# A three-layer transformer block on one core: evictions, the first row maximum and weight residues at the end of an input projection in another order, score banks rotated, compressed probabilities transposed one step later

## The chip, the core and the metric

The kernel runs on one core of a Trainium2 chip. Five engines work side by side, each through its own instructions in order: TensorE (PE) multiplies matrices into PSUM, an accumulator memory of eight banks of 128 x 512 fp32; VectorE (DVE) and ScalarE (ACT) read PSUM and work on SBUF; GpSimd (POOL) does little here; SyncE (SP) issues the DMAs. They wait for each other through semaphores, which instructions raise when they are done. The metric is the device time of one execution in microseconds. The kernel was timed three times; the median counts.

## What is computed

Two layers (a pooling mixer or latent attention, each with a SwiGLU network) are followed by a third with a wide input projection. Only this last part is touched:

```python
xn = _rmsnorm(h, norm_mix[i])
u = xn @ w_in[i]
(a_b, a_c, a_h, a_z, n_q, n_kc, n_vc, n_ks, n_vs, n_kw, n_vw, n_g, n_z,
 d_q, d_k, d_v, d_z) = jnp.split(u, split_points, axis=-1)
y_a = a_b * _short_conv(a_c * a_h, conv_w[i], conv_b[i]) * jax.nn.silu(a_z)
y_b = _nsa(...) * jax.nn.silu(n_z)      # compressed, selected and window attention, 6 heads
y_c = _dilated_mixer(...) * jax.nn.silu(d_z)
h = h + jnp.concatenate([y_a, y_b, y_c], axis=-1) @ w_out[i]
```

In `_nsa` each query block has a masked softmax over compressed keys and two masked softmaxes over plain keys (with 512 tokens every block of 64 keys is selected), each weighted by a gate, and their values are added up. All is fp32; there are 512 tokens and a model width of 1024.

## The kernel before

**Triples.** PE multiplies fp32 in three passes. Each operand is kept as a high part (fp32r) and a residue, and `triple` (L1731 to L1733) adds high x high, high x residue and residue x high. For a weight unit (128 x 2048 values, 1 MB), SP loads it to `w_raw`, ACT makes the high part `w_hi` (`split_hi`, L640), and DVE makes the residue `w_lo` (`split_lo`, L1090), in one instruction or in three thirds of 768, 640 and 640 columns. There are two buffers of each, so SP loads unit n when the residue of unit n - 2 is made (L519), and ACT splits it when PE is through with unit n - 2.

**The input projection** has 33 tiles of 128 output columns, `t` = 0 to 32; unit j of its weights holds tiles 2j and 2j + 1. A tile is 24 matmuls of 512 columns. Tiles 0 to 20 run in `w_in`, into banks `t % 4`; DVE then evicts each (`u_free`, L1495) with a multiplication by the norm's factor. PE starts tile t when tile t - 4 is evicted and the residue of unit t // 2 is made. After every odd tile DVE makes the residue of unit t // 2 + 2. Around the tiles lie smaller steps:

- Tiles 13 to 16 are keys and values. Keys are split by ACT (L889) and DVE (L1509). Value tiles 14 and 16 are transposed by PE after the next tile's matmuls (L2040), once they are evicted; their high part (L899) and residue (L1514) follow.
- After tiles 12 and 13 (raw keys and values for compression) DVE builds windows (L1408, four instructions each). After tile 15 and the value transposes PE multiplies them (64 small matmuls, L1991), and L1996 and L2000 follow after tile 16.
- During tiles 18 and 19 PE also computes the compressed scores (L2013). At t = 19 DVE masks them, takes the maximum and subtracts it (L1421 to L1426). At t = 20 ACT loads the table of the exponential (L859) and applies it (L861), and DVE sums, divides and applies the gate (L1429 to L1439). The result, in `squares`, is the compressed probabilities.
- Tiles 18 to 20 are gates; ACT applies silu to each after its eviction (L879).

**The attention steps** (`nsa`) follow: 48 steps s, one for each head, branch and query block; the blocks go from four key blocks (512 columns) down to one (128). PE's order in a step is scores into a bank of the three 0 to 2 (L2066, the mask L2068), from s = 3 on the turning (four to one transposes into bank 5 or 6, L2080) of the probabilities of step s - 3, a quarter of a projection tile from tile 21 on (`project`, into bank 3 or 4), and from s = 5 on the values (L2092, L2094). DVE takes the row maximum (L1554), divides by the row sum of the step before (L1560, L1563), and makes the residue of the turned block of four steps before (L1569). ACT makes the exponential (L917) and the high part of the turned block of three steps before (L934). In step 2 PE transposes the compressed probabilities into banks 7 and 6 (L2122); in step 3 ACT copies them (L951) and DVE makes their residue (L1587). The turning of block 1, in step 4, goes to bank 6 and waits for that residue.

The order on each engine is the order of the code; nothing is scheduled. The functions, with the lines of the profile:

Of the kernel before, what the change touches and what calls it, by code (L numbers as in the profile page):

```python
# [17 lines left out]
ALU = mybir.AluOpType  # L18
ACT = mybir.ActivationFunctionType
# [54 lines left out]
def program(nc, a, out):  # L74
    ctx = ExitStack()
    with ctx:
# [5 lines left out]
        def sem(name):  # L82
            if name not in sems:
                sems[name] = ctx.enter_context(nc.semaphore(name))
            return sems[name]
# [347 lines left out]

        def u_bank(t):
            return bank[t % 4] if t < W_MAIN else bank[3 + (t - W_MAIN) % 2]

        def pn_cells(x, u, i):

# [4 lines left out]
        def c_bank(g):  # L443

            return bank[(7, 6)[g]]
# [184 lines left out]
        def _(act):  # L630
# [279 lines left out]
            def nsa():  # L910
                def softmax_exp(s):
                    h, b, i = NSTEP[s]
                    act.wait_ge(sem("n_max"), s + 1)
                    if s >= 4:
                        act.wait_ge(sem("n_turned"), s - 3)
                    w = (i + 1) * P
                    act.activation(pm[:, s % 4, 0:w], bank[s % 3][:, 0:w], ACT.Exp, bias=neg_max[:, s % 8:s % 8 + 1],  # L917
                                   accum_out=row_sum[:, s % 8:s % 8 + 1]).then_inc(sem("n_exp"), 1)

                def dilated_query(x):  # L920

                    r = slice(64 * (x % 2), 64 * (x % 2) + 64)
                    act.wait_ge(sem("n_scored"), 8 * x + 8)
                    act.wait_ge(sem("u_free"), KINDS.index("dq") + x // 2 + 1)
                    act.activation(q_st[r, x, :], du[r, x // 2, :], ACT.Copy, scale=0.125).then_inc(sem("dq_hi"), 1)

                def turned_hi(s):
                    i, u = NSTEP[s][2], s // NB
                    act.wait_ge(sem("n_turned"), s + 1)
                    if s == 0:  # L930
                        act.wait_ge(sem("x_stored"), 16)
                    if u >= 2:
                        act.wait_ge(sem("n_pv"), NB * (u - 1))
                    act.activation(pn_cells(pn_hi, u, i), bank[5 + s % 2][:, 0:(i + 1) * P].rearrange("p (j q) -> p j q", q=P),  # L934
                                   ACT.Copy).then_inc(sem("n_hi"), 1)

                for s in range(len(NSTEP) + 7):
                    if s >= 6 and (s - 6) % 8 == 7:
                        h = (s - 6) // 8
                        act.wait_ge(sem("n_pv"), 8 * h + 8)  # L940
                        if h:
                            act.wait_ge(sem("n_sum"), h)
                        act.activation(root[0:64, :], bank[7][64:128, :], ACT.Copy).then_inc(sem("n_out_act"), 1)
                    if s < len(NSTEP):
                        softmax_exp(s)
                    if 0 <= s - 3 < len(NSTEP):
                        turned_hi(s - 3)
                    if s == 3:
                        for g in range(2):
                            act.wait_ge(sem("c_turned"), g + 1)  # L950
                            act.activation(ptc_hi[:, g, :], c_bank(g)[0:96, :], ACT.Copy).then_inc(sem("c_hi"), 1)  # L951
                    w, step = divmod(s, 4)
                    if step == 2 and w % 2 == 1 and w <= NT - W_MAIN:
                        split_hi(FIRST["w_in"] + (W_MAIN - 1 + w) // 2 + 2)
                    if s >= 13 and s % 8 == 5:
                        dilated_query((s - 13) // 8)
                    if s in (30, 34, 46):
                        g = (30, 34, 46).index(s)
                        act.wait_ge(sem("n_scored"), (24, 24, 44)[g])
                        act.wait_ge(sem("u_free"), KINDS.index("dk") + g + 1)  # L960
                        keys_hi(0, g)
# [118 lines left out]
        def _(dve):  # L1080
# [301 lines left out]
            def compress(t):  # L1382
# [44 lines left out]
                if t == 20:  # L1427
# [10 lines left out]
                    dve.wait_ge(st, 7)  # L1438
                    dve.tensor_tensor(pc, pc, wide(3), ALU.mult).then_inc(*mark("cmp_probs"))  # L1439

            def w_in():
                n0 = FIRST["w_in"]
                split_lo(n0 + 1)
# [38 lines left out]
                for t in range(W_MAIN):  # L1482
# [40 lines left out]
                    if 1 <= t <= KD:  # L1523
                        m = t - 1
                        dve.wait_ge(sem("ffn1_act"), 24)
                        dve.scalar_tensor_tensor(xT[:, m, :], xT[:, m, :], gain("norm_final", m), rstd[:, :], ALU.mult, ALU.mult)\
                           .then_inc(sem("x_normed"), 1)
                    compress(t)
                    if t % 2 == 1:
                        split_lo(n0 + t // 2 + 2)  # L1530

            def add_halves(r, ps, dst, done, low, total):
# [15 lines left out]
            def nsa():  # L1548
                dve.wait_ge(sem("z_gate"), 3)

                def row_max(s):
                    i = NSTEP[s][2]
                    dve.wait_ge(sem("n_scored"), s + 1)
                    dve.tensor_reduce(neg_max[:, s % 8:s % 8 + 1], bank[s % 3][:, 0:(i + 1) * P], AX.X, ALU.max, negate=True).then_inc(sem("n_max"), 1)  # L1554

                def normalise(s):
                    h, b, i = NSTEP[s]
                    w = (i + 1) * P
# [11 lines left out]
                                      pn_cells(pn_hi, u, i).bitcast(F32), ALU.subtract).then_inc(sem("n_lo"), 1)  # L1570

                for s in range(len(NSTEP) + 7):
                    if s < len(NSTEP):
                        row_max(s)
                    if 0 <= s - 1 < len(NSTEP):
                        normalise(s - 1)
                    if s >= 6 and (s - 6) % 8 == 7:
                        h = (s - 6) // 8
                        r = slice(64 * (h % 2), 64 * (h % 2) + 64)
                        dve.wait_ge(sem("n_out_act"), h + 1)  # L1580
                        add_halves(r, bank[7], br[r, h // 2, :], sem("n_sum"), root, sq_sum)
# [146 lines left out]
        def _(pe):  # L1728
# [327 lines left out]
            def nsa():  # L2056
                def scores(s):
                    h, b, i = NSTEP[s]
                    o = bank[s % 3][:, 0:(i + 1) * P]
                    if s == 0:  # L2060
                        pe.wait_ge(sem("nk_lo"), 8)
                        pe.wait_ge(sem("u_free"), W_MAIN)
                    if s >= 3:
                        pe.wait_ge(sem("n_exp"), s - 2)
                    for part in range(2):
                        pe.matmul(o, q_st[:, h, i * P:(i + 1) * P], k_st[:, 2 * b + h // 3, part, 0:(i + 1) * P], start=part == 0, stop=False,  # L2066
                                  skip_group_check=True)
                    pe.matmul(o[:, i * P:(i + 1) * P], ident_r[:, :], causal[:, :], start=False, stop=True, skip_group_check=True)\  # L2068
                      .then_inc(sem("n_scored"), 1)
# [44 lines left out]
                for s in range(len(NSTEP) + 5):  # L2114
                    if s < len(NSTEP):
                        scores(s)
                        if s == 2:
                            pe.wait_ge(*at("cmp_probs"))
                            for g in range(2):
                                for i in range(NB):  # L2120
# [211 lines left out]
```

## Time and profile before

| what | value |
|---|---|
| median of three runs | 1377.04 us (1375.03 to 1377.87) |
| the profiled execution | 1375.42 us |
| its span | 1373.6 us |
| PE busy | 1317.0 us, 96% |
| DVE busy | 772.4 us, 56% |
| ACT busy | 526.8 us, 38% |
| tile 0 to 20 and the first attention steps, as far as they are spoken of | 1026 to 1098 us |

Times of a row are microseconds from the start of the span; "idle before" is the time in which the engine did nothing ahead of the row, with the instruction that ended it. PE's matmuls overlap, so a matmul of 512 columns has a duration of 0.39 us, but the next one starts 0.23 us after it. On DVE and ACT, too, the next instruction starts up to 0.1 us before the end that is shown.

### The profile page before, as it was taken

How to read it: one execution, taken by the hardware profiler on the slowest of the kernel's cores; microseconds unless marked ns; L12 is line 12 of the kernel's file. 1: busy time of each engine (PE TensorE's matmuls, PEld its weight loads, DVE VectorE, ACT ScalarE, POOL GpSimd, SP SyncE). 2: the span in 40 equal slices, each digit the busy share in tenths (PEclk: the TensorE clock that was granted, in tenths of full speed). 3: DMA queues.
4: the chain of work that ended last, by engine and by line, in shares of the span. 5: the costliest groups of instructions: out<-in, count | busy, mean ns of one | idle time of the engine just before them, and what ended most of it. 6: DMA issues, size and time to landing. Idle time of an engine off the chain costs nothing.

```text
span 1373.6 us, 16147 instructions
## 1 busy us (share of the span) xinstructions
PE 1317.0 (96%) x6129; PEld 1083.6 (79%) x6129; DVE 772.4 (56%) x1067; ACT 526.8 (38%) x744; POOL 28.9 (2%) x31
## 2 busy tenths in 40 slices
PE   7899999999999899999999999999999899977997
PEld 6688888888888777788888888888887778756876
DVE  6745444444447674655444454446584678776454
ACT  5423222323334554433222223334233445555234
POOL 5000000000000000000000000000000000020000
PEclk9999999999999999999999999999999999979999
DMA  5222323223241101222323222335333120103311
GB/s 183 92 92 92 112 89 104 76 84 95 92 116 54 56 32 62 92 92 92 100 90 115 92 65 85 103 100 153 113 133 93 31 62 16 63 0 109 122 62 62
DMA packets 120887, 119.41 MB, mean 87 GB/s; under 512 B 13500, under 2 KB 117896, under 8 KB 120584
## 3 DMA queue, kind: packets, MB, share of 16 engines
q1 hardware_dynamic: 120784, 118.76, 27.3%
q8 instruction: 31, 0.51, 0.2%
q14 instruction: 16, 0.13, 0.0%
q10 hardware_dynamic: 56, 0.01, 0.0%
HBM read 114.57 MB, written 4.19 MB: 86 GB/s over the span
## 4 chain that ended last, share of the span: by engine, by line
PE 85%; DVE 9%; ACT 3%; issue 2%; DMA 1%; SPq 0%; DVEq 0%; ACTq 0%
PE psum L1731 25%; PE psum L1733 25%; PE psum L1732 25%; DVE w_lo L1090 1%; PE psum L2094 1%; PE psum L1934 1%; PE psum L1911 1%; PE psum L2080 1%; PE psum L2066 1%; ACT w_hi L640 1%; PE psum L1771 1%; DMA band<-in_c_band 1%; PE psum L2152 1%; PE psum L1921 0%; DVE du L1408 0%
## 5 line engine op out<-in xcount | busy, mean ns | idle before, releaser
L1731 PE MATMUL psum<-xg_hi,w_hi 128*128 128x512 f32 x1072 | 427.0, 398 | 3.9 <-DVE xg_lo L1645 2.9
L1733 PE MATMUL psum<-xg_hi,w_lo 128*128 128x512 f32 x1072 | 418.2, 390 | 0.0
L1732 PE MATMUL psum<-xg_lo,w_hi 128*128 128x512 f32 x1072 | 418.0, 390 | 0.0
L1731 PEld LDWEIGHTS psum<-xg_hi,w_hi 128*128 128x128 f32 x1072 | 202.0, 188 | 47.8 <-DVE xg_lo L1645 3.4
L1733 PEld LDWEIGHTS psum<-xg_hi,w_lo 128*128 128x128 f32 x1072 | 201.5, 188 | 42.4
L1732 PEld LDWEIGHTS psum<-xg_lo,w_hi 128*128 128x128 f32 x1072 | 201.9, 188 | 40.8 <-issue 1.5
L1207 DVE TENSOR_TENSOR w_lo<-w_raw,w_hi 128x2048 fp32r<-128x2048 f32 x42 | 96.3, 2293 | 152.5 <-ACT w_hi L719 152.5
L1231 DVE TENSOR_TENSOR w_lo<-w_raw,w_hi 128x2048 fp32r<-128x2048 f32 x32 | 73.4, 2293 | 115.9 <-ACT w_hi L738 115.9
L1731 PE MATMUL psum<-act_hi,w_hi 128*128 128x512 f32 x352 | 137.2, 390 | 0.0
L1732 PE MATMUL psum<-act_lo,w_hi 128*128 128x512 f32 x352 | 136.9, 389 | 0.0
L1733 PE MATMUL psum<-act_hi,w_lo 128*128 128x512 f32 x352 | 136.9, 389 | 0.0
L719 ACT ACTIVATE w_hi<-w_raw 128x2048 fp32r<-128x2048 f32 x42 | 80.3, 1911 | 140.6 <-PE psum L1733 140.5
L738 ACT ACTIVATE w_hi<-w_raw 128x2048 fp32r<-128x2048 f32 x32 | 61.2, 1914 | 117.6 <-PE psum L1733 117.6
L1090 DVE TENSOR_TENSOR w_lo<-w_raw,w_hi 128x2048 fp32r<-128x2048 f32 (+4 forms) x60 | 88.7, 1478 | 26.4 <-ACT w_hi L640 26.3
L640 ACT ACTIVATE w_hi<-w_raw 128x2048 fp32r<-128x2048 f32 (+1 forms) x38 | 71.2, 1875 | 29.6 <-PE psum L1733 29.3
L1731 PEld LDWEIGHTS psum<-act_hi,w_hi 128*128 128x128 f32 x352 | 66.1, 188 | 14.3 <-DVE w_lo L1231 0.6
L1732 PEld LDWEIGHTS psum<-act_lo,w_hi 128*128 128x128 f32 x352 | 66.1, 188 | 13.7
L1733 PEld LDWEIGHTS psum<-act_hi,w_lo 128*128 128x128 f32 x352 | 66.1, 188 | 13.6
L722 ACT ACTIVATE root<-squares 128x512 f32<-128x512 f32 x44 | 27.8, 632 | 100.4 <-DVE squares L1212 100.4
L724 ACT ACTIVATE act_hi<-squares 128x512 f32 (+1 forms) x44 | 27.8, 632 | 86.6 <-DVE squares L1217 86.6
L1214 DVE TENSOR_TENSOR squares<-psum,rstd 128x512 f32<-128x512 f32 x44 | 30.4, 691 | 47.9 <-PE psum L1733 47.9
L1220 DVE TENSOR_TENSOR act_lo<-squares,act_hi 128x512 f32 (+1 forms) x44 | 30.5, 693 | 39.9 <-ACT act_hi L724 39.9
(360 smaller groups left out, 1670.2 us busy)
## 6 DMA issues: line engine op xcount, KB each, us to landing
w_raw<-in_ffn_w_gate SPq DMA_DIRECT2D x22, 1024.0 KB, 5.2
w_raw<-in_ffn_w_up SPq DMA_DIRECT2D x22, 1024.0 KB, 5.1
w_raw<-in_w_in SPq DMA_DIRECT2D x16, 1024.0 KB, 5.5
w_raw<-in_ffn_w_down SPq DMA_DIRECT2D x16, 768.0 KB, 4.1
w_raw<-in_ffn_w_down SPq DMA_DIRECT2D x16, 640.0 KB, 3.9
w_raw<-in_mla_w_o SPq DMA_DIRECT2D x4, 1024.0 KB, 4.7
w_raw<-in_w_out SPq DMA_DIRECT2D x4, 1024.0 KB, 5.1
w_raw<-in_w_ple_gate SPq DMA_DIRECT2D x4, 1024.0 KB, 5.1
```

What stands on the lines that cost most here:

```text
L640: hi = act.activation(w_hi[:, n % 2, c], raw(n)[:, c], ACT.Copy)
L719: act.activation(w_hi[:, n % 2, :], raw(n), ACT.Copy).then_inc(hi_sem, 1)
L722: act.activation(gate_s, gate_z, ACT.Silu).then_inc(ga, 1)
L738: act.activation(w_hi[:, n % 2, :], raw(n), ACT.Copy).then_inc(hi_sem, 1)
L1090: lo = dve.tensor_tensor(w_lo[:, n % 2, c], raw(n)[:, c], w_hi[:, n % 2, c].bitcast(F32), ALU.subtract)
L1207: dve.tensor_tensor(w_lo[:, n % 2, :], raw(n), w_hi[:, n % 2, :].bitcast(F32), ALU.subtract).then_inc(lo_sem, 1)
L1214: dve.tensor_tensor(up_z, bank[2 + c][:, :], rstd[:, :], ALU.mult).then_inc(gd, 1)
L1220: dve.tensor_tensor(act_lo[:, f, :].rearrange("p a t -> p (a t)"), gate_z, act_hi[:, f, :].bitcast(F32).rearrange("p a t -> p (a t)"), ALU ...
L1231: dve.tensor_tensor(w_lo[:, n % 2, :], raw(n), w_hi[:, n % 2, :].bitcast(F32), ALU.subtract).then_inc(lo_sem, 1)
L1731: pe.matmul(o, wh, xh, start=start, stop=False, skip_group_check=True)
L1732: pe.matmul(o, wh, xl, start=False, stop=False, skip_group_check=True)
L1733: return pe.matmul(o, wl, xh, start=False, stop=stop, skip_group_check=True)
```

## The change

The evictions of tiles 14 and 20 go ahead of a weight residue on DVE. Tile 14's goes ahead of that of unit 8, which moves from t = 13 to t = 14. Tile 20's goes ahead of that of unit 11, which moves from t = 19 to t = 20 and is made in thirds: two behind the first row maximum, which itself moves from `nsa` into `w_in`, and the last behind the first normalisation of step 1.

The score banks are rotated (`n_bank`), so that steps 0, 1, 2 use banks 1, 2, 0, which tiles 17, 18 and 20 had. PE therefore waits at step 0 for the eviction of tile 18 and only at step 2 for that of tile 20.

PE transposes the compressed probabilities in step 3, ahead of the first turning. ACT copies them ahead of the high part of the first turned block, no longer behind it.

```diff
+        def n_bank(s):
+            return bank[(s + 1) % 3]
...
-                    act.activation(pm[:, s % 4, 0:w], bank[s % 3][:, 0:w], ACT.Exp, bias=neg_max[:, s % 8:s % 8 + 1],
+                    act.activation(pm[:, s % 4, 0:w], n_bank(s)[:, 0:w], ACT.Exp, bias=neg_max[:, s % 8:s % 8 + 1],
...
-                    if 0 <= s - 3 < len(NSTEP):
-                        turned_hi(s - 3)
                     if s == 3:
                         for g in range(2):
                             act.wait_ge(sem("c_turned"), g + 1)
                             act.activation(ptc_hi[:, g, :], c_bank(g)[0:96, :], ACT.Copy).then_inc(sem("c_hi"), 1)
+                    if 0 <= s - 3 < len(NSTEP):
+                        turned_hi(s - 3)
...
+            def row_max(s):
+
+                i = NSTEP[s][2]
+                dve.wait_ge(sem("n_scored"), s + 1)
+                dve.tensor_reduce(neg_max[:, s % 8:s % 8 + 1], n_bank(s)[:, 0:(i + 1) * P], AX.X, ALU.max, negate=True).then_inc(sem("n_max"), 1)
+
             def w_in():
...
+                    if t == 14:
+                        split_lo(n0 + 8)
+                    if t == 20:
+                        row_max(0)
+                        split_lo(n0 + 11, 0)
+                        split_lo(n0 + 11, 1)
                     compress(t)
-                    if t % 2 == 1:
+                    if t % 2 == 1 and t not in (13, 19):
                         split_lo(n0 + t // 2 + 2)
...
                 for s in range(len(NSTEP) + 7):
-                    if s < len(NSTEP):
+                    if 0 < s < len(NSTEP):
                         row_max(s)
                     if 0 <= s - 1 < len(NSTEP):
                         normalise(s - 1)
+                    if s == 1:
+                        split_lo(FIRST["w_in"] + 11, 2)
...
                 def scores(s):
                     h, b, i = NSTEP[s]
-                    o = bank[s % 3][:, 0:(i + 1) * P]
+                    o = n_bank(s)[:, 0:(i + 1) * P]
                     if s == 0:
                         pe.wait_ge(sem("nk_lo"), 8)
+                        pe.wait_ge(sem("u_free"), W_MAIN - 2)
+                    if s == 2:
                         pe.wait_ge(sem("u_free"), W_MAIN)
...
                         scores(s)
-                        if s == 2:
+                        if s == 3:
                             pe.wait_ge(*at("cmp_probs"))
```

The order on DVE around tile 14, before (`du<-pm` are the windows of tile 13, `squares<-psum` the evictions of tiles 14, 15 and 16, `k_st` the keys' residues, `w_lo` the residues of units 8 and 9):

```order
L1408 TENSOR_TENSOR du<-pm,rstd 64x16x32 x4
L1090 TENSOR_TENSOR w_lo<-w_raw,w_hi 128x2048
L1495 TENSOR_TENSOR squares<-psum,sq_sum 128x512 x2
L1509 TENSOR_TENSOR k_st<-squares,k_st 64x512 x4
L1090 TENSOR_TENSOR w_lo<-w_raw,w_hi 128x2048
L1495 TENSOR_TENSOR squares<-psum,sq_sum 128x512
```

and now:

```order
L1411 TENSOR_TENSOR du<-pm,rstd 64x16x32 x4
L1504 TENSOR_TENSOR squares<-psum,sq_sum 128x512
L1093 TENSOR_TENSOR w_lo<-w_raw,w_hi 128x2048
L1504 TENSOR_TENSOR squares<-psum,sq_sum 128x512
L1518 TENSOR_TENSOR k_st<-squares,k_st 64x512 x4
L1093 TENSOR_TENSOR w_lo<-w_raw,w_hi 128x2048
```

The residue of unit 8 has moved from ahead of the eviction of tile 14 to between those of tiles 14 and 15.

DVE around tile 20, before (`squares<-squares` at the top is the end of the compressed scores' shift, `br<-psum` the eviction of tile 20, `rstd` the sums and factors of the compressed softmax):

```order
L1426 TENSOR_TENSOR squares<-squares,rstd 128x768
L1090 TENSOR_TENSOR w_lo<-w_raw,w_hi 128x2048
L1495 TENSOR_TENSOR br<-psum,sq_sum 128x512
L1429 TENSOR_REDUCE rstd<-squares 128x24
L1431 RECIPROCAL rstd<-rstd 128x24
```

and now:

```order
L1429 TENSOR_TENSOR squares<-squares,rstd 128x768
L1504 TENSOR_TENSOR br<-psum,sq_sum 128x512
L1448 TENSOR_REDUCE neg_max<-psum 128x1
L1093 TENSOR_TENSOR w_lo<-w_raw,w_hi 128x768
L1093 TENSOR_TENSOR w_lo<-w_raw,w_hi 128x640
L1432 TENSOR_REDUCE rstd<-squares 128x24
```

The whole residue of unit 11 ahead of the eviction is gone; the first row maximum (`neg_max`) and two thirds of the residue stand behind it, ahead of the sums.

DVE at the start of the attention steps, before (the last instruction of the compressed probabilities, then row maxima, and the normalisation of step 0, L1560 and L1563):

```order
L1439 TENSOR_TENSOR squares<-squares,rstd 128x768
L1554 TENSOR_REDUCE neg_max<-psum 128x1 x2
L1560 RECIPROCAL row_inv<-row_sum 128x1
L1563 TENSOR_SCALAR pm<-pm,row_inv,rstd 128x512
L1554 TENSOR_REDUCE neg_max<-psum 128x1
```

and now:

```order
L1442 TENSOR_TENSOR squares<-squares,rstd 128x768
L1448 TENSOR_REDUCE neg_max<-psum 128x1
L1570 RECIPROCAL row_inv<-row_sum 128x1
L1573 TENSOR_SCALAR pm<-pm,row_inv,rstd 128x512
L1093 TENSOR_TENSOR w_lo<-w_raw,w_hi 128x640
L1448 TENSOR_REDUCE neg_max<-psum 128x1
```

Of the two row maxima one is left, and the last third of unit 11's residue stands behind the first normalisation.

## Rows read from the trace of the kernel before

**Rows 1.** The page: chain that ended last by engine, and issues of this projection's weights.

```profile
PE 85%; DVE 9%; ACT 3%; issue 2%; DMA 1%; SPq 0%; DVEq 0%; ACTq 0%
...
w_raw<-in_w_in SPq DMA_DIRECT2D x16, 1024.0 KB, 5.5
```

**Rows 2.** PE in order of time: start, duration, operation, [idle before, what ended it].

```profile
1030.13 0.39 PE L1733 MATMUL psum<-xg_hi,w_lo 128*128 128x512 f32 x1
1033.06 0.66 PE L2040 MATMUL psum<-ident,squares 128*128 128x128 f32 x4 [2.54 <-DVE squares L1495]
...
1037.53 0.50 PE L1731 MATMUL psum<-xg_hi,w_hi 128*128 128x512 f32 x1
...
1043.20 0.43 PE L1996 MATMUL psum<-sq_sum,du 64*128 64x64 f32 x2
...
1072.70 0.39 PE L1733 MATMUL psum<-xg_hi,w_lo 128*128 128x512 f32 x1
1074.41 0.70 PE L2066 MATMUL psum<-k_st,q_st 128*128 128x512 f32 x2 [1.32 <-DVE br L1495]
...
1079.90 1.08 PE L2122 MATMUL psum<-ident,squares 128*96 128x128 f32 x8 [1.15 <-DVE squares L1439]
...
1086.08 0.52 PE L2080 MATMUL psum<-ident,pm 128*128 128x128 f32 x3 [1.07 <-DVE ptc_lo L1587]
```

**Rows 3.** DVE in order of time, around tile 14.

```profile
1030.11 2.29 DVE L1090 TENSOR_TENSOR w_lo<-w_raw,w_hi 128x2048 fp32r<-128x2048 f32 x1
1032.32 1.28 DVE L1495 TENSOR_TENSOR squares<-psum,sq_sum 128x512 f32<-128x512 f32 x2
...
1043.30 0.69 DVE L1495 TENSOR_TENSOR squares<-psum,sq_sum 128x512 f32<-128x512 f32 x1 [2.82 <-PE psum L1733]
```

**Rows 4.** DVE in order of time, around tile 20 and the first attention steps.

```profile
1071.38 2.29 DVE L1090 TENSOR_TENSOR w_lo<-w_raw,w_hi 128x2048 fp32r<-128x2048 f32 x1
1073.58 0.69 DVE L1495 TENSOR_TENSOR br<-psum,sq_sum 128x512 f32<-128x512 f32 x1
1077.12 0.95 DVE L1429 TENSOR_REDUCE rstd<-squares 128x24 f32<-128x768 f32 x1 [2.86 <-ACT squares L861]
...
1079.76 1.15 DVE L1554 TENSOR_REDUCE neg_max<-psum 128x1 f32<-128x512 f32 x2
1081.29 0.16 DVE L1560 RECIPROCAL row_inv<-row_sum 128x1 f32<-128x1 f32 x1 [0.38 <-ACT pm L917]
```

**Rows 5.** DVE in later attention steps: a row maximum and a residue's third.

```profile
1098.89 0.56 DVE L1554 TENSOR_REDUCE neg_max<-psum 128x1 f32<-128x384 f32 x1 [0.24 <-PE psum L2068]
1099.37 0.15 DVE L1560 RECIPROCAL row_inv<-row_sum 128x1 f32<-128x1 f32 x1
...
1100.48 0.81 DVE L1090 TENSOR_TENSOR w_lo<-w_raw,w_hi 128x640 fp32r<-128x640 f32 x1
1101.21 0.42 DVE L1554 TENSOR_REDUCE neg_max<-psum 128x1 f32<-128x256 f32 x1
```

**Rows 6.** ACT in step 3: the first turned block, then the compressed probabilities.

```profile
1083.55 0.59 ACT L934 ACTIVATE pn_hi<-psum 128x512 fp32r<-128x512 f32 x1
1084.03 1.07 ACT L951 ACTIVATE v_st<-psum 96x512 fp32r<-96x512 f32 x2
```

**Rows 7.** Unit 13: its load's issue on SP, and its high part on ACT.

```profile
1073.69 0.37 SPq L519 DMA_DIRECT2D w_raw<-in_w_in  x1
...
1112.34 1.91 ACT L640 ACTIVATE w_hi<-w_raw 128x2048 fp32r<-128x2048 f32 x1
```

**Rows 8.** Stretches: length, busy time and (count) of each engine, granted clock (PEclk), DMA.

```profile
1030.00:1034.00 4.00, 1.46 (x13) 0.87 (x12) 3.58 (x4) 0.36 (x1) 0.00 (x0) 1.00 0.13 13
...
1087.00:1098.00 11.00, 11.00 (x60) 8.99 (x59) 7.62 (x20) 6.12 (x16) 0.00 (x0) 1.00 0.00 0
...
1205.00:1215.00 10.00, 9.08 (x40) 7.57 (x40) 7.52 (x12) 3.64 (x7) 0.00 (x0) 0.66 0.00 0
1220.00:1230.00 10.00, 6.46 (x27) 6.06 (x28) 6.13 (x11) 5.77 (x13) 5.90 (x5) 0.50 0.00 0
```

More of the change, by code:

```diff
@@ L1549, in nsa @@
                 dve.wait_ge(sem("z_gate"), 3)
[L1551 to L1554, printed above, removed]
                 def normalise(s):
```

## The prediction

> **What bounds the kernel now.** I read the page's chain first: TensorE (PE) carries 85% of it [rows 1]. So only time in which PE waits in the changed stretch can be won; DVE or ACT time counts where PE waits for it. The reader should then go down PE's rows in order of time, in the stretch from the end of the input projection to the first attention steps, looking for rows with idle time before them [rows 2]. There are four. PE waits 2.54 us for the eviction of tile 14, 1.32 us for the eviction of tile 20, 1.15 us for the compressed probabilities, 1.07 us for their residue: 6.08 us together, and 3.54 without the first. Then DVE's rows, to see what that engine did while PE waited [rows 3, 4]: both evictions stood behind a whole weight residue of 2.29 us that nobody needed yet.
>
> **The first wait, tile 14.** The residue of unit 8 starts at 1030.11 and the eviction only at 1032.32 [rows 3]. In the new order the eviction starts at 1030.11, since tile 14's sum was ready long before: PE was already at the last matmul of tile 15 at 1030.13 [rows 2]. PE's transposes followed the eviction's start by 0.74 (1032.32 to 1033.06), so they start at 1030.85: **2.21 us** won, and 0.33 of the idle time stays. What is late next? The residue of unit 8 now ends at about 1030.75 + 2.29 = 1033.0 (half of the 1.28 that two evictions took is 0.64), 0.7 later. PE needs it for tile 16, which started at 1037.53 and moves to 1035.32, so 2.3 us remain in hand. The load of unit 10 behind that residue on SP moves by the same 0.7. Its 1 MB takes 5.5 us to land [rows 1], so it is there near 1038.6; ACT may split unit 10 only when tile 17 has left unit 8, and tile 16 alone lasts until about 1041 (1043.20 - 2.21 [rows 2]). DVE sat idle 2.82 us before the eviction of tile 16 [rows 3], so that eviction can follow PE 2.21 us earlier with 0.6 in hand. After it DVE and ACT wait for PE, tile by tile; the chain moves as a whole.
>
> **The second, tile 20.** The residue of unit 11 starts at 1071.38, the eviction at 1073.58 with no idle time before it [rows 4]. Tile 20's last matmul starts at 1072.70 and lasts 0.39 [rows 2], so its sum stands at 1073.09. Ahead of the residue the eviction starts then: **0.49 us**. At the ends this is 0 (the records' ends are modelled) and 0.88 (the matmul's start). PE itself no longer waits for this eviction, since the first two score blocks go to banks freed by tiles 17 and 18; but ACT's gate, its table load, the compressed exponential and the softmax of the compressed scores hang on it, so it is still the root of the chain that PE meets three steps later.
>
> **The third, from that eviction to the second turning of probabilities.** This turning writes bank 6, which the compressed probabilities leave only when their residue is made. Eviction to turning: 1073.58 to 1086.08, 12.50 us [rows 2, 4]. I walk it in the new order. Eviction to the sum of compressed exponentials, 3.54, has 2.86 us of DVE idle at its end [rows 4]. The first row maximum and two thirds of the residue now go there: 0.64 + 0.88 + 0.73 = 2.25, estimates from starts of like rows (a maximum of 384 columns takes 0.48 from 1098.89 to 1099.37, a residue of 640 takes 0.73 from 1100.48 to 1101.21 [rows 5]; those of 512 and 768 are scaled from them), so 0.6 is in hand and 3.54 stays. The maximum needs the first score block, whose large matmuls took 0.70 from their start [rows 2]; right behind tile 20 that is done when the eviction is. The softmax tail, 2.64 (1077.12 to 1079.76), stays. Then, in place of two row maxima and a wait for ACT, 1.53 (1079.76 to 1081.29), stands one row maximum of 384 columns, 0.48 [rows 5]: -1.05. The last third of the residue follows the first normalisation: +0.73 [rows 5]. From there to the fourth exponential nothing changes. On ACT the copy of the compressed probabilities now goes ahead of the first block's copy, which stood before it for 0.48 (1083.55 to 1084.03 [rows 6]): -0.48. Copy to turning, 2.05, stays. Sum: 12.50 - 1.05 + 0.73 - 0.48 = 11.70, so **0.80 us** less. Bounds: with full durations in place of starts (0.81 for 640 columns and 0.56 for 384 [rows 5], scaled alike) the three take 2.53 and still fit under the 2.86; if the last third were hidden it would be 1.53; if ACT's first exponential came late, as before, the 0.38 us that DVE waited for it [rows 4] would come back: 0.42.
>
> **Does PE get there in time?** From tile 20's last matmul to the turning PE spent 13.38 us, 3.54 of it idle, so 9.84 of work. It starts at 1070.49 now and could be there at 1080.33; the chain lets it go at 1086.08 - 3.50 = 1082.58. So the wait for the eviction of tile 20 goes, and what is late next is the compressed softmax: some 0.5 us at its transposes, a little at the first turning, most of the remaining 2.25 us at the second. The transposes that move one step later are the same eight; they stop stalling the third projection step, which fills the gap. Idle time falls from 6.08 to 0.33 + 2.25, which is the same 3.50.
>
> **Edits at nothing.** The rotation of the banks changes no instruction's size. The load of unit 13, on SP behind the last third, is issued near 1079 instead of 1073.69; ACT splits it at 1112.34, or 3.5 earlier [rows 7], so over 20 us cover it. After the second turning all engines stand as in the kernel before, only 3.5 us earlier.
>
> **The sum.** 2.21 + 0.49 + 0.80 = 3.50 us. The profiled execution took 1375.42 (span 1373.6), so it would take 1371.9. It lies 1.6 below the median of the runs; the saving is one of dependencies, not of that execution, so I take it off the median: 1377.04 - 3.50 = **1373.5**. That is 0.25%; a measurement of this kernel can tell about 0.2%, or 2.75 us, from no change.
>
> **Rivals.** *Slower: the clock.* The remaining waits now lie within six us, with little work between them. Late in the kernel, where PE's work is thin, the granted clock went to 0.66 over one stretch of 10 us and to 0.50, the lower level of 1.2 GHz, over another [rows 8]. If that happened here, PE, which was busy all of the 11 us from 1087 on [rows 8], would lose 3.4 to 5.0 us: 1376.9 to 1378.5, the upper end slower than before. It decides from about 7 us at the lower level, which cost the 3.5 won. Against it: in 1030 to 1034, with one wait of 2.54 us and PE busy 1.46 of 4 us, the clock stayed at 1.00 [rows 8], and the longest new wait is shorter. The Trainium skill (TensorE: Matmul & The Clock Gate, "What's actually happening") says the lower clock is the default state, which only activity releases, and so speaks against any change that gathers waits in one place. The late stretches agree with it; the stretch at 1030 shows a gap that the clock survived.
>
> *Only the first wait is won.* DVE now waits for the first score block with the two thirds and the softmax of the compressed scores queued behind. If the score block or the residue's high part came 1.9 us later than I put them, the 0.6 in hand would be gone and so would the second and third terms: 1377.04 - 2.21 = 1374.8. For it: a strict queue with many things behind one wait. Against it: the block follows tile 20's last matmul without a wait, and the high part of unit 11 hangs on tile 19, a whole tile earlier.
>
> *The change doesn't do what it says.* If the eviction of tile 14 still waited for something else, its 2.21 would stay: 1375.7. Nothing in the rows is left for it to wait for; tile 15's eviction ran right behind tile 14's [rows 3].
>
> *More is won*: the last third hides in a wait of DVE, 1372.8.
>
> **How the numbers follow.** The forecast has 0.75, with a range of its own from 1372.3 to 1374.9 (terms at their bounds, and the spread of the runs' median). Only the first wait 0.10; the clock 0.08; the change not effective 0.02; more 0.05. The forecast's own range with the partial case and part of the clock's give 1371.5 to 1376.5. Faster by more than 2.75 us means below 1374.3: most of the forecast and the case of more, 0.70. Slower, above 1379.8, needs a clock loss beyond both rows: 0.03. The rest, 0.27, is within.
>
> **What would show it.** Before the value transposes of tile 14 PE should be idle some 0.3 us. The first score block should follow tile 20 with no idle time. PE should wait 0.3 to 0.7 us before the transposes of the compressed probabilities and 1.5 to 2 us before the second turning, behind the residue of those probabilities. From the eviction of tile 20 to the second turning it should be 11.7 us, and the clock 1.00 throughout. A stall at the chunk of tile 16, or of the second projected tile of the attention steps (tile 22) for the last third, or a fall of the clock after 1080, would prove me wrong; so would idle time that comes back in later attention steps.

## The result, and the profile after

| | before | after |
|---|---|---|
| median, five runs of each | 1375.52 us | 1369.86 us (1368.54 to 1372.07) |
| ratio, 95% interval | | 0.9956 (0.9942 to 0.9970) |
| the profiled execution | 1375.42 us | 1372.07 us |
| its span, mean granted clock | 1373.6 us, 0.986 | 1370.3 us, 0.986 |
| mean granted clock of the five runs | | 0.986, 0.988, 0.990, 0.990, 0.990 |

The change is faster, by 5.7 us in the medians; 1373.5 had been predicted, with 1371.5 as the lower end. Two more runs moved the median of the kernel before from 1377.04 to 1375.52; the granted clocks of these five runs are not known. The two profiled executions differ by 3.35 us only. Both numbers have to be explained.

First PE in order of time, after, which answers to [rows 2]:

```profile
1030.01 0.39 PE L1745 MATMUL psum<-xg_hi,w_lo 128*128 128x512 f32 x1
1030.77 0.66 PE L2052 MATMUL psum<-ident,squares 128*128 128x128 f32 x4 [0.38 <-DVE squares L1504]
...
1070.42 0.39 PE L1745 MATMUL psum<-xg_hi,w_lo 128*128 128x512 f32 x1
1070.65 0.61 PE L2080 MATMUL psum<-k_st,q_st 128*128 128x512 f32 x2
...
1077.18 1.08 PE L2136 MATMUL psum<-ident,squares 128*96 128x128 f32 x8 [0.52 <-DVE squares L1442]
...
1082.53 0.52 PE L2094 MATMUL psum<-ident,pm 128*128 128x128 f32 x3 [1.66 <-DVE ptc_lo L1599]
```

The wait ahead of tile 14's transposes is down from 2.54 to 0.38 us. The first score block follows tile 20 without a wait, the compressed probabilities are waited for 0.52 in place of 1.15 us, and the wait ahead of the second turning has grown from 1.07 to 1.66. That turning stands at 1082.53, 3.55 earlier than before. Of this, 0.12 was there already at tile 15's last matmul (1030.01, before 1030.13); from that matmul to the turning it is 52.52 us in place of 55.95, 3.43 less. DVE in the same stretch, which answers to [rows 3, 4]:

```profile
1030.03 0.69 DVE L1504 TENSOR_TENSOR squares<-psum,sq_sum 128x512 f32<-128x512 f32 x1
1030.63 2.28 DVE L1093 TENSOR_TENSOR w_lo<-w_raw,w_hi 128x2048 fp32r<-128x2048 f32 x1
...
1041.02 0.69 DVE L1504 TENSOR_TENSOR squares<-psum,sq_sum 128x512 f32<-128x512 f32 x1 [0.61 <-PE psum L1745]
...
1070.85 0.69 DVE L1504 TENSOR_TENSOR br<-psum,sq_sum 128x512 f32<-128x512 f32 x1 [1.67 <-PE psum L1745]
1071.46 0.68 DVE L1448 TENSOR_REDUCE neg_max<-psum 128x1 f32<-128x512 f32 x1
1072.05 1.69 DVE L1093 TENSOR_TENSOR w_lo<-w_raw,w_hi 128x768 fp32r<-128x768 f32 x2
1074.40 0.95 DVE L1432 TENSOR_REDUCE rstd<-squares 128x24 f32<-128x768 f32 x1 [0.66 <-ACT squares L864]
...
1077.04 0.55 DVE L1448 TENSOR_REDUCE neg_max<-psum 128x1 f32<-128x384 f32 x1
1077.51 0.16 DVE L1570 RECIPROCAL row_inv<-row_sum 128x1 f32<-128x1 f32 x1
1077.70 0.55 DVE L1573 TENSOR_SCALAR pm<-pm,row_inv,rstd 128x512 f32<-128x512 f32 x1
1078.16 0.82 DVE L1093 TENSOR_TENSOR w_lo<-w_raw,w_hi 128x640 fp32r<-128x640 f32 x1
```

The first row maximum and two thirds of the residue fill the time in which DVE waited for ACT's exponential; 0.66 of the 2.86 us is left. From the eviction of tile 20 (1070.85) to the second turning it is 11.68 us, before 12.50. On ACT the copy now stands ahead of the first turned block, where [rows 6] had it behind:

```profile
1080.49 1.06 ACT L952 ACTIVATE v_st<-psum 96x512 fp32r<-96x512 f32 x2
1081.45 0.59 ACT L937 ACTIVATE pn_hi<-psum 128x512 fp32r<-128x512 f32 x1
```

From the second turning to the end of the span the kernel before took 1373.6 - 1086.08 = 287.5 us, the changed one 1370.3 - 1082.53 = 287.8. So in this pair of traces the whole gain lies ahead of that turning, and 0.2 of it is lost behind. What the other runs of the changed kernel gained beyond that, the experiments had to find.

### The profile page after: what moved, and what is told of

The parts are those of the page before. It is cut to its first block, busy times and chain, and to the rows that moved or that the text cites. A ratio compares the mean times of both kernels' runs of the same rounds, so it can differ in the third digit from the quotient of the medians.

```text
span 1370.3 us, 16149 instructions
## 1 busy us (share of the span) xinstructions
PE 1317.1 (96%) x6129; PEld 1083.8 (79%) x6129; DVE 772.5 (56%) x1069; ACT 527.0 (38%) x744; POOL 29.0 (2%) x31
## 4 chain that ended last, share of the span: by engine, by line
PE 86%; DVE 8%; ACT 3%; issue 2%; DMA 1%; SPq 0%; DVEq 0%; ACTq 0%
PE psum L1743 25%; PE psum L1745 25%; PE psum L1744 25%; DVE w_lo L1093 1%; PE psum L2108 1%; PE psum L1946 1%; PE psum L1923 1%; PE psum L2094 1%; PE psum L2080 1%; ACT w_hi L643 1%; PE psum L2166 1%; DMA band<-in_c_band 1%; PE psum L1783 1%; PE psum L1933 0%; DVE du L1411 0%
```

## The experiments

Times of several sessions on several chips follow; each kernel is compared with runs of the kernel before on its own chip. A mean clock is the mean of the granted clocks of its runs.

**The kernels again (e1, e2, e9, e16), and each half of the change alone (e3, e4).** The edit of e3 to the kernel before is

```diff
+                    if t == 14:
+                        split_lo(n0 + 8)
                     compress(t)
-                    if t % 2 == 1:
+                    if t % 2 == 1 and t != 13:
```

and that of e4 to the changed kernel takes just this out again:

```diff
-                    if t == 14:
-                        split_lo(n0 + 8)
...
-                    if t % 2 == 1 and t not in (13, 19):
+                    if t % 2 == 1 and t != 19:
```

> The kernel before, unchanged, timed against itself, with the span and the granted clock of every run. Theory A (the change saves the 3.5 us of the chain; the other 2.2 us of the first comparison are the clock of TensorE in single runs): ratio 1.000 within 0.002, and runs at a mean clock of 0.990 take some 3.5 us less than runs at 0.986 (about 1372 against 1375.5 us). Rival B (the change saves 5.7 us whatever the clock): runs stay near 1375.5 us and do not go with the clock. Rival C (the first comparison lay between two chips or moments): ratio 1.000 and all runs moved together.

> The changed kernel, unchanged, on the same chip as the other three. A: ratio near 0.9975 (-3.5 us) where the clocks of both kernels are alike, otherwise off by about 0.9 us for each 0.001 of mean clock; the second turning of probabilities 3.5 us earlier than before. B: ratio 0.9956 again at equal clocks. C: ratio 0.9975.

> The kernel before with one edit: the residue of unit 8 behind the eviction of tile 14. By the terms of the prediction: idle before the value transposes of tile 14 from 2.54 to 0.3 us, everything behind it 2.2 us earlier, the later stalls as before; -2.2 us (ratio 0.9984) at equal clocks. B: -2.2 or more, with a part that no row of this stretch shows.

> The changed kernel with the residue of unit 8 back ahead of the eviction of tile 14, so only the second and third terms: idle of 2.54 us before the value transposes as before, the eviction of tile 20 0.5 us earlier relative to tile 20's end, from it to the second turning 11.7 us in place of 12.5; -1.3 us (ratio 0.9991) at equal clocks. B: more than that, and e3 and e4 add up to 5.7 us.

| kernel | median us | runs | ratio to before (95%) | mean clock |
|---|---|---|---|---|
| e1, before | 1375.15 | 11 | 0.9999 (0.9991 to 1.0008) | 0.9866 |
| e2, changed | 1369.44 | 6 | 0.9960 (0.9948 to 0.9972) | 0.9892 |
| e3, tile 14 alone | 1372.03 | 12 | 0.9981 (0.9972 to 0.9989) | 0.9867 |
| e4, the rest alone | 1372.50 | 12 | 0.9982 (0.9971 to 0.9993) | 0.9880 |

In the traces the halves behave as the sum has them. With tile 14's edit alone, PE waits 0.29 us for it and the later waits stay (1.07 at the second turning); with the rest alone the first wait is 2.50 and the later ones are those of the changed kernel:

```profile
1030.62 0.66 PE L2042 MATMUL psum<-ident,squares 128*128 128x128 f32 x4 [0.29 <-DVE squares L1495]
```

```profile
1032.40 0.66 PE L2050 MATMUL psum<-ident,squares 128*128 128x128 f32 x4 [2.50 <-DVE squares L1504]
...
1084.16 0.52 PE L2092 MATMUL psum<-ident,pm 128*128 128x128 f32 x3 [1.67 <-DVE ptc_lo L1597]
```

The times go with the clock, whatever the kernel: the seven runs of e1 at 0.986 took 1374.95 to 1375.70 us, its run at 0.989 took 1372.80 (a run at 0.987 took 1376.30, so there is other scatter too); e2's run at 0.986 took 1372.11, its four at 0.990 took 1368.48 to 1369.59. So I fitted parallel straight lines by least squares: a level for each kernel and one common slope, over 103 runs of the kernel before and 113 of the others (without those with fillers, below). The slope is 0.76 us less for each 0.001 of mean clock. The levels at equal clock, against the kernel before, with about two standard errors:

| kernel | difference at equal clock | by the sum |
|---|---|---|
| changed (27 runs) | -3.6 +- 0.3 us | -3.5 |
| e3, tile 14 alone | -2.3 +- 0.4 | -2.2 |
| e4, the rest alone | -1.2 +- 0.4 | -1.3 |

That speaks for theory A (the change saves its chain, the rest is the clock) and against B (it saves 5.7 us at any clock): at equal clock the change is worth its chain, and the halves add up to it. What the change may do to the clock itself is left out by this way of counting.

**Where the clock differs.** Four traces of the changed kernel exist. Two of them by stretches of time (length, busy time and count of PE, weight loads, DVE, ACT, POOL, then the granted clock, DMA share and GB/s), the profiled run at 0.986 and e2 at 0.990:

```profile
1190.00:1212.00 22.00, 18.23 (x89) 14.62 (x87) 17.10 (x34) 11.34 (x22) 0.00 (x0) 0.84 0.00 1
1212.00:1232.00 20.00, 13.84 (x72) 11.54 (x70) 14.12 (x24) 13.32 (x27) 8.64 (x6) 0.74 0.00 0
1232.00:1256.00 24.00, 16.74 (x89) 14.06 (x89) 14.65 (x28) 13.74 (x28) 0.00 (x0) 0.86 0.25 89
```

```profile
1190.00:1212.00 22.00, 17.89 (x95) 14.04 (x94) 17.93 (x35) 12.29 (x25) 0.00 (x0) 0.92 0.00 1
1212.00:1232.00 20.00, 13.46 (x66) 11.62 (x65) 13.50 (x25) 12.80 (x25) 8.41 (x6) 0.74 0.00 0
1232.00:1256.00 24.00, 15.92 (x97) 12.57 (x98) 17.05 (x32) 15.47 (x32) 0.00 (x0) 1.00 0.24 89
```

The same program had 0.84 and 0.86 in one run where it had 0.92 and 1.00 in another. The second turning of e2:

```profile
1082.44 0.52 PE L2094 MATMUL psum<-ident,pm 128*128 128x128 f32 x3 [1.69 <-DVE ptc_lo L1599]
```

From there to the end it took 287.8 us in the first and 1366.8 - 1082.44 = 284.4 in the second. The other two traces of this kernel agree: 1369.1 - 1081.49 = 287.6 in e16, at 0.986, and 1367.0 - 1082.90 = 284.1 in e9, at 0.990. The kernel before with a pattern like the first took 287.5, e4 with the second 1368.5 - 1084.16 = 284.3. So in these traces this part goes by the pattern of the clock, not by the kernel, and two runs of one kernel differ by 3.4 us in it, as much as the whole chain gave.

**Does the change set the pattern? (e5, e6, e9 to e12, e16).** Matmuls of no use ahead of tile 17 move the late stages in time without any other change; 15 of them in e5 and e12, 6 in e6, 2 in e10 (on the kernel before) and e11:

```diff
+                    if t == 17:
+                        for _ in range(15):
+                            pe.matmul(u_bank(t)[:, :], hi_tiles(n, 8)[0][:, 0, 0:P], xg_hi[:, 0, :], start=True, stop=True, skip_group_check=True)
```

> The changed kernel with 15 more matmuls of 512 columns ahead of tile 17 on TensorE, written where tile 17 then starts afresh; nothing else is changed. They put the late stages back to the time at which they stand in the kernel before (15 x 0.227 = 3.4 us later), without its waits. Theory P (the clock's falls in the late stages hang on the time since the start at which those stages run): mean clocks go back to those of before, most near 0.986, and the time to about 1375.2 us. Theory H (they don't; the changed kernel loses falls because its own waits are shorter): clocks stay mostly at 0.989 to 0.990, and the time is 3.4 us above the changed kernel's, 1372.9 us.

> The same with 6 matmuls (1.36 us), which puts the late stages where they stand with the tile 14 edit alone (2.1 us earlier than before). P: clocks like those of that kernel, 0.986 to 0.988 and none at 0.990, about 1372.2 us. H: clocks mostly 0.989 to 0.990, 1370.8 us.

> The changed kernel again, on the same chip as the three beside it. What is open: at equal mean clock it is 3.4 us faster than before, and its runs have a higher mean clock (0.989 against 0.986) on top. In the traces so far the falls of the clock behind the second turning, and with them the time from there to the end, go by where the first fall lies after the turning (120.3 and 120.5 us: 287.6 and 287.8 us in the kernel before and the changed one; 121.1 and 121.2: 284.4 both), not by the kernel. Theory G (each kernel meets some of these places more often than others, because the falls keep some relation to the start): most runs at 0.989 to 0.990 again, about 1369.7 us. Theory L (the place is drawn anew in each run, alike for all kernels): clocks spread over 0.986 to 0.990 like the others' here, mean near 0.987, about 1371.3 us.

> The kernel before with two more matmuls of 512 columns ahead of tile 17 (0.45 us more work, so that the late stages run 0.45 us later). G: if most runs of the kernel before lie at 120.3 us, they move to the place of short falls at about 120.8 to 121.2; most clocks 0.989 to 0.990 and a time near 1373 us, faster than before in spite of the added work. L: clocks as before, 0.45 us slower at equal clocks, about 1375.9 us.

> The changed kernel with the same two matmuls. G: most runs stay at 0.988 to 0.990 or go on to the next place (0.988), about 1370.5 us. L: 0.45 us over the changed kernel at equal clocks, clocks spread as in the others.

> The changed kernel with 15 more matmuls again (3.4 us), on the chip of the changed kernel itself. If the late stages' absolute time sets the clock, the mean is that of the kernel before (0.986, 1375 us); if it is drawn alike for all kernels (L), the mean clock equals that of the changed kernel beside it and the time is 3.4 us above it.

> The changed kernel once more, on the chip of e13 to e15. If its clock is drawn like the others', mean 0.987 and 1371 us; if the change raises it, mean 0.989 and 1369.7 us.

| kernel | median us | runs | ratio to before (95%) | mean clock | at equal clock |
|---|---|---|---|---|---|
| e5, changed + 15 | 1374.24 | 11 | 0.9986 (0.9977 to 0.9995) | 0.9870 | -0.5 +- 0.4 |
| e12, changed + 15 | 1374.44 | 11 | 0.9988 (0.9979 to 0.9997) | 0.9871 | -0.6 +- 0.4 |
| e6, changed + 6 | 1372.98 | 10 | 0.9980 (0.9971 to 0.9990) | 0.9871 | -1.7 +- 0.5 |
| e11, changed + 2 | 1372.35 | 7 | 0.9972 (0.9961 to 0.9984) | 0.9866 | -3.2 +- 0.6 |
| e10, before + 2 | 1374.24 | 11 | 0.9996 (0.9986 to 1.0007) | 0.9872 | +0.4 +- 0.4 |
| e9, changed | 1371.07 | 6 | 0.9968 (0.9956 to 0.9980) | 0.9873 | |
| e16, changed | 1371.59 | 10 | 0.9972 (0.9963 to 0.9981) | 0.9866 | |

At equal clock the added matmuls show (0.227 us each). Theory P, that the absolute time of the late stages sets the clock, isn't borne out: e12 stands 3.37 us behind the changed kernel on its own chip (e9) at the same mean clock, 0.9871 against 0.9873, and three runs of e5, two of e12 and one of e6 had 0.990, which the kernel before never had. Theory H, that the changed kernel keeps 0.989 to 0.990, fails with e5, e6, e9 and e16. e11 is nearer to theory L (the pattern is drawn anew in each run, alike for all kernels) than to G (each kernel meets some patterns more often than others): 0.9866, where G had 0.988 or more. e10 fits neither: 0.9872, between the 0.9862 of the kernel before on its chip (L) and the 0.989 of G, and 1374.24 us, between 1375.9 and 1373.

The changed kernel itself, in four sessions, had mean clocks of 0.9888, 0.9892, 0.9873 and 0.9866, and its advantage in the medians was 5.7, 5.7, 4.3 and 3.3 us; about 3.5 us of each are the chain. So the pattern is drawn from run to run, and the first comparison drew many runs with the short one. That it is drawn alike for all kernels, as L says, is not shown: 9 of 27 runs of the changed kernel and 5 of 12 of e4 had 0.990, but none of 103 of the kernel before and none of 12 of e3. The mean clocks are 0.9877 for the changed kernel and 0.9862, the lowest of all, for the kernel before. Whether the change, and its second half above all, makes the short pattern more frequent stays open. The wait at tile 14, behind which the clock fell in e1's trace below, is too little for it: the fall took 0.16 x 4 + 0.26 x 4 = 1.7 us of full clock, an estimate of 0.0012 of the mean, and of the five traces with that wait (2.50 to 2.55 us; before, e1, e4, e10, e14) only one has it.

**Two terms of the chain (e7, e8).** e7 puts ACT's copy of the compressed probabilities behind the first turned block again; e8 makes the residue of unit 11 in one piece behind the first row maximum:

```diff
                     if t == 20:
                         row_max(0)
-                        split_lo(n0 + 11, 0)
-                        split_lo(n0 + 11, 1)
+                        split_lo(n0 + 11)
...
-                    if s == 1:
-                        split_lo(FIRST["w_in"] + 11, 2)
```

> The changed kernel with ACT's copy of the compressed probabilities behind the first turned block's again. By the third term the second turning comes 0.48 us later and PE waits 2.1 to 2.2 us there in place of 1.7, so +0.48 us at equal clocks (ratio to the kernel before 0.9978 without any effect of the clock). If the swap was worth nothing, the second turning stays where it is; if the longer wait lets the clock fall, PEclk is under 1.00 after the second turning and 2 to 5 us come on top.

> The changed kernel with the whole residue of unit 11 in one piece right behind the first row maximum, and no third behind the first normalisation. By the third term the last third (0.73 us) goes off the chain and its 0.73 meets 0.66 of idle time, so the sums start about 0.1 later and the second turning comes 0.6 to 0.7 us earlier than in the changed kernel: from the eviction of tile 20 to the second turning 11.0 us in place of 11.7; -0.65 us against the changed kernel at equal clocks. If the idle time is not enough, it stays the same.

e7: median 1371.97, ratio 0.9968 (0.9957 to 0.9979), 2.6 +- 0.5 us better than before at equal clock, so about 1 us of the 3.6 is gone; the 0.48 of the term lies within the noise of that. Its trace, PE in order of time and then stretches with the granted clock, shows the wait that was expected, and something more:

```profile
1082.80 0.52 PE L2094 MATMUL psum<-ident,pm 128*128 128x128 f32 x3 [2.15 <-DVE ptc_lo L1599]
```

```profile
1078.00:1083.00 5.00, 2.81 (x16) 2.23 (x16) 3.96 (x11) 2.56 (x8) 0.00 (x0) 1.00 0.60 172
1083.00:1088.00 5.00, 5.00 (x20) 4.25 (x19) 3.42 (x9) 2.10 (x6) 0.00 (x0) 0.66 0.11 37
```

The wait is 0.49 longer than the changed kernel's 1.66, as the term has it. Behind it the clock fell in this run, to 0.66 over 5 us: an estimate of 0.34 x 5 = 1.7 us. That is the clock rival of the prediction, in the place that it named, with a wait of 2.15 us, at about half of the lower price that it gave (3.4).

e8: median 1370.29, ratio 0.9956 (0.9942 to 0.9969), 3.9 +- 0.6 us at equal clock. DVE in order of time:

```profile
1071.08 0.69 DVE L1504 TENSOR_TENSOR br<-psum,sq_sum 128x512 f32<-128x512 f32 x1 [1.67 <-PE psum L1742]
1071.69 0.68 DVE L1448 TENSOR_REDUCE neg_max<-psum 128x1 f32<-128x512 f32 x1
1072.29 2.28 DVE L1093 TENSOR_TENSOR w_lo<-w_raw,w_hi 128x2048 fp32r<-128x2048 f32 x1
1074.63 0.95 DVE L1432 TENSOR_REDUCE rstd<-squares 128x24 f32<-128x768 f32 x1
```

and its second turning on PE:

```profile
1082.03 0.52 PE L2091 MATMUL psum<-ident,pm 128*128 128x128 f32 x3 [0.94 <-DVE ptc_lo L1596]
```

The sums start 3.55 us after the eviction, as in the changed kernel: the whole residue just fits under ACT's exponential. The second turning comes 1082.03 - 1071.08 = 10.95 us after the eviction in place of 11.68. So the last third costs the changed kernel 0.73 on the chain. In the time itself 0.3 +- 0.7 us are seen, which is not told from nothing.

**Holding the clock (e13, e14, e15).** PE's waits at the end of the attention steps and in the dilated stage are filled with matmuls into a bank that no one reads, in the changed kernel, in the kernel before, and in e8:

```diff
+            def fill(o, n):
+                for _ in range(n):
+                    pe.matmul(o[:, :], ident_r[:, :], k_st[:, 3, 0, :], start=True, stop=True, skip_group_check=True)
...
+                    if s >= 44:
+                        if s == 44:
+                            pe.wait_ge(sem("u_free"), NT - 1)
+                        fill(bank[3], {44: 5, 46: 6, 47: 2}.get(s, 0))
                     pe.wait_ge(sem("n_probs"), s + 1)
...
+                        if (x, n) in ((0, 2), (5, 2), (7, 0)):
+                            fill(bank[2 if x == 0 else 1], {0: 14, 5: 4, 7: 3}[x])
```

> The changed kernel with matmuls of no use in PE's waits: 13 in the last four turnings of the attention steps, 14, 4 and 3 ahead of three fills of the dilated turnings. Theory F (the falls behind the second turning come from these waits and set the scatter): the falls between 1200 and 1255 us become fewer or shorter, the mean clock rises to 0.993 or more, runs agree within 1 us, and the time is 1364 to 1368 us. If the fillers only stand in the way of the work behind them: up to 7 us slower than the changed kernel, with the falls as they were.

> The kernel before with the same fillers. F: as e13, but slower by the chain's 3.5 us alone, less scattered, at a mean clock equal to e13's within 0.001 (less where the 2.5 us wait of tile 14 lets the clock fall: 1.3 us more in such runs). If the change itself raises the clock in the late stages, e13 stays 5 us ahead and its clock higher by 0.002.

> The changed kernel with the residue of unit 11 whole behind the first row maximum, and the same fillers. 0.4 to 0.7 us less than e13 at equal clocks: the fastest of all.

| kernel | median us | runs | ratio to before (95%) | mean clock |
|---|---|---|---|---|
| e13, changed, filled | 1367.04 (1366.39 to 1368.17) | 6 | 0.9943 (0.9931 to 0.9955) | 0.9942 |
| e14, before, filled | 1371.14 (1370.14 to 1373.81) | 8 | 0.9979 (0.9968 to 0.9990) | 0.9931 |
| e15, e8, filled | 1367.65 | 6 | 0.9947 (0.9934 to 0.9960) | 0.993 |

One execution of e15 took 4716.6 us; it is left out of its mean clock and of the ratio, and nothing here explains it (without it the median is 1367.39). The same stretches of e13:

```profile
1190.00:1212.00 22.00, 19.37 (x107) 15.65 (x107) 18.34 (x36) 12.48 (x26) 0.00 (x0) 1.00 0.02 7
1212.00:1232.00 20.00, 14.88 (x97) 12.50 (x96) 14.18 (x25) 13.23 (x26) 8.46 (x6) 1.00 0.00 1
1232.00:1256.00 24.00, 17.84 (x94) 13.98 (x93) 17.72 (x32) 15.70 (x31) 0.00 (x0) 0.93 0.24 88
```

The clock is 1.00 where it was 0.84 and 0.74. The fillers add work and take 4.6 us off the changed kernel beside it (1371.59, e16) and 3.8 off the kernel before (1374.92). From the second turning to the end it is 283.2 us in e13 (1366.4 - 1083.25) and 283.3 in e14 (1368.3 - 1085.00): alike. At a clock of 0.994 the five runs of e13 took 1366.55 to 1368.17 us, mean 1367.3, and the four of e14 1370.14 to 1370.97, mean 1370.5: 3.2 us between them, near the 3.5 of the chain. Over all their runs the medians lie 4.1 us and the mean clocks 0.0011 apart. That is between what theory F had (3.5 us, within 0.001) and what a clock raised by the change itself would give (5 us, 0.002), so this question isn't settled here either. The runs of e13 spread over 1.8 us, where 1 was expected. e13 beats both kernels, and the changed one clearly. The whole residue of e15 was to give 0.4 to 0.7 us more; nothing of it can be seen.

## What held and what failed

- **Tile 14, 2.21 us.** From tile 15's last matmul to the transposes of tile 14 it is 0.76 us now where it was 2.93 [rows 2]: 2.17, and 0.38 of idle time stays (0.33 predicted). e3 gave 2.3 +- 0.4. What was to be late next wasn't: DVE still waits 0.61 for tile 16, as foreseen.
- **Tile 20, 0.49 us.** The eviction starts 0.43 after the last matmul's start (1070.42 to 1070.85) where it was 0.88: 0.45.
- **The chain to the second turning, 0.80 us.** 11.68 us in place of 12.50: 0.82. Its parts held too: sums 3.55 behind the eviction, two thirds hidden, the last third 0.73 (e8), the swap 0.49 (e7).
- **PE's new waits.** 0.52 and 1.66 us, foreseen as 0.5 and most of 2.25.
- **The forecast's place, and nothing given back later.** The second turning came 3.55 us earlier, at 1082.53 where 1082.58 was forecast; the profiled execution took 3.35 less. The closeness of the first is partly luck: tile 15's last matmul, where the stretch begins, stands between 1028.99 and 1030.44 in the four traces of the changed kernel. From that matmul to the turning they have 52.45 to 52.52 us where the kernel before had 55.95: 3.43 to 3.50 less, for 3.50 forecast.
- **What failed is the step "The sum", in its last move.** The forecast was 3.6 us too high, in two parts: 1.6 of the base from which the saving was taken, and 2.0 of the clock in the late stages, which the sum put at nothing. The saving was taken off the median of three runs, 1377.04, on the ground that it is one of dependencies and not of that execution. That median was itself a draw: with 5 to 29 runs a session the kernel before stands at 1374.9 to 1375.5. Off the profiled execution, whose clock of 0.986 is the usual one of the kernel before, the sum gave 1371.9; that execution's counterpart took 1372.07. The median of the changed kernel, 1369.86, is 2.0 lower still.
- **The range left out a term**: the clock of the late stages, from run to run. Rows 8 showed 0.66 and 0.50 there, and I read them as what might happen at the new waits, not as something that the next run might not repeat. The changed kernel's runs lay between 0.986 and 0.990, from 1372.1 down to 1368.5 us: a spread of 3.6 us, as large as the saving. In the first comparison most were at the fast end, which took the median to 1369.86, under the range.
- **The clock rival** named the right place, but was priced too high for one fall (3.4 to 5.0 us; e7's is an estimate of 1.7, e1's below took 1.35) and dismissed on weak ground. That the clock stayed at 1.00 in one run behind a wait of 2.54 us showed only that it can. e1, the same kernel with the same wait, shows the other draw:

```profile
1033.06 1.12 PE L2040 MATMUL psum<-ident,squares 128*128 128x128 f32 x4 [2.50 <-DVE squares L1495]
```

```profile
1030.00:1034.00 4.00, 1.50 (x7) 0.86 (x5) 3.57 (x4) 0.37 (x1) 0.00 (x0) 0.84 0.10 13
1034.00:1038.00 4.00, 4.00 (x52) 3.90 (x52) 2.75 (x4) 3.90 (x5) 0.00 (x0) 0.74 0.79 252
```

  There the transposes took 1.12 us in place of 0.66, and those of tile 16 began at 1050.83, 1.35 later than the 1049.48 of the first trace. The changed kernel's waits of 0.38 and 1.66 us show no fall in any of its traces. So the removed wait was worth 2.2 us against the first trace and 3.5 against e1's.
- **Only the first wait is won; the change does nothing; more is won**: the first two did not come. More came, but not from the last third, which stayed on the chain.

## What to carry to other kernels

A chain walked link by link, with a price for each from start to start, gave the way to a turning 52 us further on to within 0.07 us; what it cannot give is the time of a run whose clock is drawn anew. Ahead of a forecast, look at every stage whose granted clock is below 1.00 in the one trace that there is, and put its whole cost, both ways, into the range; take the saving off the trace that it was read from, and judge the result at equal clock and, beside that, the clocks themselves. Where an engine only waits, work of no use can be the cheapest gain: 4.6 us here, against 3.5 for a careful reordering.

## What the runs showed of the hardware

The granted clock of TensorE is not fixed by the program alone here. The same kernel in 103 runs had mean clocks from 0.983 to 0.989, and by the lines fitted above each 0.001 was worth 0.76 us. The Trainium skill (TensorE: Matmul & The Clock Gate, "What's actually happening") says that the watch which sets the clock runs freely and isn't reset when a kernel starts. These runs fit that, since equal programs had their falls in different places; the watch itself shows in no trace.

Waits of 2.50 us (e1) and 2.15 us (e7) were each followed by a stretch at the lower level of 1.2 GHz: the clock reads 0.50 from 1033 to 1036 us in e1 and from 1084 to 1086 in e7. Waits of 2.50 to 2.55 us in four other traces were not. Matmuls of no use in the waits kept the clock at the higher level for longer: it read 1.00 where it had been 0.84 and 0.74. The mean went from 0.9866 (e16) to 0.9942 (e13), and the time fell although 34 matmuls had been added. The Trainium skill (TensorE: Matmul & The Clock Gate, "What's actually happening") says that activity is what releases the lower clock; these traces agree.
